# Value product of an attention turned over: values as the stationary operand, heads written in transposed form

## The chip, the cores and the metric

The kernel runs on one core of one Trainium2 chip. The metric is the device time of one execution, in microseconds (us): the median of three runs. Beside it stands one profiled execution, from which every duration below is read.

## The reference

One layer of a hybrid backbone over 128 context tokens and 1024 latent tokens, width 1024: an input projection, three token mixers side by side (mLSTM, HGRN2, grouped-query attention), a gated merge, a SwiGLU FFN and a last RMSNorm. The change is in the attention alone: 8 query heads of 64 values, 2 key/value heads (4 query heads share one). The latent queries see 9 blocks of 128 keys (8 latent, 1 cached), the context queries see one block.

```python
def one(qblk):
    s = jnp.einsum('bqkgd,bskd->bkgqs', qblk, k).astype(jnp.float32) * scale
    p = jax.nn.softmax(s, axis=-1).astype(v.dtype)
    return jnp.einsum('bkgqs,bskd->bqkgd', p, v)
```

## The kernel before, in words

The kernel runs in phases with a barrier of all engines between them (class `Phase`). The attention phase (`attention`) stands between HGRN2 and the merge (`blend`). Each engine has its own program, written out by hand; the order on an engine is the order in the text, and semaphores (`sem[...]`) tie the engines together.

The latent queries are taken in 8 tiles of 128 (`i`), and each tile in two groups, one for each key/value head (`kv`): 16 groups, numbered `n = 2 * i + kv`. A group has 4 query heads of 128 queries, so 512 columns. In a group TensorE does, for each key block `j` of 9:

- `scores` (lines 1594, 1595): two products with 512 moving columns give the scores of 128 keys by 512 queries in one of three PSUM banks. ScalarE takes the exponential of the bank (line 1707) into `pt`.
- `values` (line 1604), two blocks behind the scores: for each of the 4 heads, 128 columns of `pt` (keys by queries) are the stationary operand, and 65 columns of `va` are the moving one: the 64 values of the head and a column of ones, whose product is the sum of the softmax. All land in PSUM bank 7 (`OB`), queries in the partitions, 4 x 65 columns. Since the four heads share a bank, a product with a row of zeros (`nil`, line 1602) opens it ahead of the first block.
- `shift_scores` (line 1581), at `j` 1, 3, 5 and 7: the scores of the next group for one head, 128 queries by 1152 keys in three products, only to find each query's maximum. VectorE takes it with one reduction over 1152 columns (line 1813) and writes its negative (line 1815). The banks of these scores are the same three each time, so TensorE waits for the reduction of head `a - 1` (`mx`) before it writes head `a`.

Between groups TensorE turns the next queries and their maxima (`queries`, line 1523, and `shifts`, line 1528).

When a group's last value product is done, VectorE's `normed` (lines 1819, 1820) takes the reciprocal of the 4 sums of each query and multiplies 4 x 64 columns with it into `y`, then raises `on`. Bank 7 is single: the first value product of the next group (`values` with `j == 0`) waits for that `on`. After `normed` VectorE goes on to `split` the queries of a later group (lines 1778, 1779) and then to the four reductions of the next group.

Once per tile, at `j == 3` of its first group, TensorE's `output` (line 1612) transposes the `y` of the tile before (4 blocks of 128 x 128), ScalarE copies it from PSUM into `yt` (line 1696) and issues the DMA that writes it to DRAM (line 1698). The context tokens go the same way ahead of the loop: lines 1568, 1805 and 1806. `use` numbers the uses of the one PSUM bank for transposes, 5 for each tile.

Of the kernel before, what the change touches and what calls it, by code (L numbers as in the profile page):

```python
# [16 lines left out]
BF16 = mybir.dt.bfloat16  # L17
ALU = mybir.AluOpType
# [1388 lines left out]
def attention(nc, g):  # L1407
# [14 lines left out]
    with Phase(nc, "att") as ph:  # L1422
# [5 lines left out]
        va = ph.sb("va", [P, NK, KV, H1])  # L1428
        nil = ph.sb("nil", [1, G * H1], BF16)
# [17 lines left out]
        rs = ph.sb("rs", [P, KV, G])  # L1447
        mxc, rsc = ph.sb("mxc", [P, AH]), ph.sb("rsc", [P, AH])
        y = ph.sb("y", [P, AH, HD])
# [9 lines left out]
        use = lambda i, k: 2 + 5 * i + k  # L1459

        @block.sync
        def _(sp):
            tok = lambda c, w: g.tok_dram[:, c:c + w].rearrange("(t p) v -> p t v", p=P)
            with nc.allow_non_contiguous_dma(reason="rows of 64 values"):
# [5 lines left out]
                for kv in range(KV):  # L1470
                    src = g.tok_dram[:, C_AV + kv * HD:C_AV + kv * HD + HD]
                    sp.dma_start(va[:, 0:8, kv, 0:HD], src[CTX:T, :].rearrange("(t p) v -> p t v", p=P)).then_inc(sem["kv"], 16)
                    sp.dma_start(va[:, 9, kv, 0:HD], src[0:CTX, :]).then_inc(sem["kv"], 16)
                    sp.dma_start(va[:, 8, kv, 0:HD], io["cache_v"][:, kv * HD:kv * HD + HD]).then_inc(sem["kv"], 16)
# [57 lines left out]
        def _(pe):  # L1532
# [64 lines left out]
            def values(n, kv, j):  # L1597
                pe.wait_ge(sem["ex"], 9 * n + j + 4)
                if j == 0:
                    pe.wait_ge(sem["on"], n + 1)  # L1600

                    pe.matmul(ps[:, OB, 0:G * H1], nil[:, 0:P], nil[:], start=True, stop=False)
                for a in range(G):
                    mm = pe.matmul(ps[:, OB, a * H1:a * H1 + H1], pt[j % 3][:, a * P:a * P + P], va[:, j, kv, :],  # L1604
                                   start=False, stop=j == NT - 1 and a == G - 1)
                mm.then_inc(sem["pv"], 1)

            def output(u, i):
                pe.wait_ge(sem["on"], 2 * i + 1)
                pe.wait_ge(sem["pte"], u)  # L1610
                for t in range(4):
                    mm = pe.transpose(ps[:, PT, t * P:t * P + P],
                                      y[:, 2 * t:2 * t + 2, :].rearrange("p h d -> p (h d)"), g.ident[:])
                mm.then_inc(sem["ptm"], 1)

            def group(i, kv, more):

                n, nkv = 2 * i + kv, 1 - kv
                u = use(i, 0 if kv == 0 else 3)
                pe.wait_ge(sem["pte"], use(i, 0 if kv == 0 else 3))  # L1620
# [6 lines left out]
                for j in range(NT):  # L1627
# [8 lines left out]
                    if j == 3 and kv == 0:  # L1636
                        output(use(i, 1), i)
                if more:
                    shifts(n + 1, nkv, use(i, 2 if kv == 0 else 4))
# [16 lines left out]
            output(use(7, 3), 8)  # L1656

        @block.scalar
        def _(act):
# [22 lines left out]
            act.sem_inc(sem["yout"], 16)  # L1682
# [9 lines left out]
            def output(u, i):  # L1692

                act.wait_ge(sem["ptm"], u + 1)
                act.wait_ge(sem["yout"], 16 * i + 16)
                act.activation(yt[:].rearrange("p t n -> p (t n)"), ps[:, PT, :], ACT.Copy).then_inc(sem["pte"], 1)
                act.wait_ge(sem["pte"], u + 1)
                act.dma_start(g.y_dram[2 * 4 * P:, bass.ds(i * P, P)].rearrange("(t p) n -> p t n", p=P), yt[:]).then_inc(sem["yout"], 16)

            def group(i, kv, more):  # L1700
                n = 2 * i + kv
                if more:
                    queries(use(i, 0 if kv == 0 else 3), 1 - kv)
                for j in range(NT):
# [3 lines left out]
                    if j == 3 and kv == 0:  # L1708
                        output(use(i, 1), i)
                if more:  # L1710
                    shifts(use(i, 2 if kv == 0 else 4), 1 - kv)
# [8 lines left out]
            output(use(7, 3), 8)  # L1720
            act.wait_ge(sem["yout"], 16 * 10)

        @block.vector
        def _(v):
# [76 lines left out]
            r4 = rsc[:].rearrange("p (k a) -> p k a", k=KV)  # L1801
            yk = y[:].rearrange("p (a k) d -> p k a d", k=KV)
            heads = lambda bank: ps[:, bank, 0:G * H1].rearrange("p (a n) -> p a n", a=G)
# [28 lines left out]
            def tile(i, more, more2):  # L1832
                for kv in range(KV):
                    if more:
# [3 lines left out]
                        else:  # L1838
                            v.wait_ge(sem["ptm"], use(i, 3))
# [10 lines left out]
                    normed(2 * i + kv, kv)  # L1850
# [704 lines left out]
```

## Time and profile before

| | |
|---|---|
| median of 3 runs | 2768.97 us |
| lowest, highest | 2766.86, 2769.77 us |
| profiled execution | 2766.86 us, of which its span is 2765.1 us |
| mean granted TensorE clock | 0.954 of 2.4 GHz |
| TensorE busy with matmuls | 2510.4 us (91%) |
| VectorE busy | 1156.7 us (42%) |
| ScalarE busy | 656.3 us (24%) |
| GpSimd busy | 164.1 us (6%) |
| attention phase | about 1261 to 1583 us after the span's start; its 16 groups from 1327 to 1578 |

TensorE's records are those of single passes through its queue: a product of f32 operands that are not in the fast fp32r form leaves two weight loads and two matmuls in the trace. So the 576 value products of line 1604 stand there as 1152 records. The ends of matmuls are modelled and overlap the next start; what a matmul costs in a full queue is the distance from its start to the next start.

### The profile page before, as it was taken

The numbers are of one execution on the slowest core, as the hardware profiler recorded it, in microseconds if no ns is written. First come the engines' busy times: TensorE is split into PE (matmuls) and PEld (weight loads), VectorE is DVE, ScalarE is ACT, GpSimd is POOL, SyncE is SP. The second block draws the span as 40 slices with busy tenths as digits, with TensorE's granted clock in tenths as the row PEclk, the third lists the DMA queues.
The fourth block names the chain that finished last, engine by engine and source line by source line (L and its number), as shares of the span: only waits on it lengthen the run. The fifth ranks groups of instructions, "written<-read, shape, count | busy, mean of one in ns | idle before, by whom it ended". The sixth has DMA issues, their size and how long they took to land. (4 is left out here: it accounts for less than half of the span.)

```text
span 2765.1 us, 41899 instructions
## 1 busy us (share of the span) xinstructions
PE 2510.4 (91%) x17419; PEld 2269.0 (82%) x17419; DVE 1156.7 (42%) x1729; ACT 656.3 (24%) x983; POOL 164.1 (6%) x187
## 2 busy tenths in 40 slices
PE   6799999998799799993999999979999999999991
PEld 2688899991699698883799899769999999999990
DVE  4110000004355355564555445553444544445446
ACT  3211111110233233323344333322111111111101
POOL 0000000000010000002022000011000000000003
PEclk9899999998899899996899999989999999999996
DMA  4322212117444413213000154311111011110004
GB/s 191 126 106 81 79 69 97 73 44 255 171 163 154 156 56 103 96 39 117 12 19 12 41 223 159 114 61 69 46 46 43 25 46 46 46 46 35 18 0 159
DMA packets 94108, 237.69 MB, mean 86 GB/s; under 512 B 16406, under 2 KB 53734, under 8 KB 85162
## 3 DMA queue, kind: packets, MB, share of 16 engines
q1 hardware_dynamic: 61804, 170.05, 17.6%
q10 hardware_dynamic: 28224, 50.81, 4.9%
q0 software_dynamic: 3968, 15.21, 1.6%
q8 instruction: 86, 1.41, 0.2%
q14 instruction: 26, 0.21, 0.0%
HBM read 179.20 MB, written 56.90 MB: 85 GB/s over the span
## 5 line engine op out<-in xcount | busy, mean ns | idle before, releaser
L55 PE MATMUL ps<-ys,wt 128*128 128x384 f32 x2688 | 706.3, 338 | 13.1 <-DVEq L2289 9.1
L55 PEld LDWEIGHTS ps<-ys,wt 128*128 128x128 f32 x2688 | 494.8, 189 | 31.5 <-DVEq L2289 9.5
L2256 DVE TENSOR_TENSOR merged<-merged,ps 128x512 f32<-128x512 f32 x396 | 272.3, 688 | 379.4 <-PE ps L55 375.7
L55 PE MATMUL ps<-xb,wt 128*128 128x384 f32 x1056 | 358.9, 340 | 0.0
L55 PE MATMUL ps<-zb 128*128 128x512 f32 x1188 | 339.9, 395 | 0.9 <-DVE merged L2256 0.3
L323 DVE TENSOR_TENSOR prj_wlo<-prj_raw,prj_whi 128x2048 fp32r<-128x2048 f32 (+1 forms) x21 | 48.0, 2298 | 455.8 <-ACT prj_whi L347 455.8
L55 PEld LDWEIGHTS ps<-zb 128*128 128x128 f32 x1188 | 216.2, 187 | 22.6 <-DVE merged L2256 4.6
L55 PEld LDWEIGHTS ps<-xb,wt 128*128 128x128 f32 x1056 | 198.5, 188 | 17.7
L55 PE MATMUL ps<-prj_whi,h_hi 128*128 128x512 f32 (+1 forms) x432 | 162.3, 376 | 23.5 <-DVE prj_wlo L323 21.1
L55 PE MATMUL ps<-h_hi,prj_whi 128*128 128x384 f32 x480 | 161.4, 336 | 5.9 <-PE ps L55 5.1
L55 PE MATMUL ps<-prj_wlo,h_hi 128*128 128x512 f32 (+1 forms) x432 | 161.5, 374 | 0.0
L55 PE MATMUL ps<-prj_whi,h_lo 128*128 128x512 f32 (+1 forms) x432 | 161.5, 374 | 0.0
L55 PE MATMUL ps<-h_hi,prj_wlo 128*128 128x384 f32 x480 | 160.4, 334 | 0.0
L55 PE MATMUL ps<-h_lo,prj_whi 128*128 128x384 f32 x480 | 160.4, 334 | 0.0
L1604 PEld LDWEIGHTS ps<-att_va,att_pt 128*128 128x128 f32 x1152 | 145.4, 191 | 6.3
L1604 PE MATMUL ps<-att_va,att_pt 128*128 128x65 f32 x1152 | 144.1, 270 | 0.0
L2232 ACT ACTIVATE zb<-zf 128x384 fp32r<-128x384 f32 x66 | 34.7, 526 | 391.4 <-DVE zf L2262 391.4
L1813 DVE TENSOR_REDUCE att_mx<-ps 128x1 f32<-128x1152 f32 x64 | 86.9, 1358 | 77.0 <-PE ps L1581 76.3
L55 PE MATMUL ps<-h_hi,hgr_gwhi 128*128 128x384 f32 x288 | 103.9, 361 | 16.6 <-DVE hgr_gwlo L642 11.9
L55 PEld LDWEIGHTS ps<-prj_whi,h_hi 128*128 128x128 f32 x432 | 81.6, 189 | 39.8 <-issue 24.6
L1707 ACT ACTIVATE att_pt<-ps 128x512 f32<-128x512 f32 x144 | 83.5, 597 | 101.5 <-PE ps L1595 95.8
L2224 ACT ACTIVATE zf<-ps 128x384 f32<-128x384 f32 x66 | 32.5, 492 | 305.1 <-PE ps L55 305.1
(325 smaller groups left out, 3995.9 us busy)
## 6 DMA issues: line engine op xcount, KB each, us to landing
wraw<-in_w_ffn_in SPq DMA_DIRECT2D x22, 1024.0 KB, 5.5
gat_ada<-in_w_ada SPq DMA_DIRECT2D x8, 2048.0 KB, 7.7
xf<-bg_dram POOLq DMA_DIRECT2D x24, 576.0 KB, 4.1
tok_dram<-prj_tst ACTq DMA_DIRECT2D x45, 256.0 KB, 2.0
feat_dram<-prj_fst ACTq DMA_DIRECT2D x20, 576.0 KB, 2.8
zf<-in_w_ffn_out SPq DMA_DIRECT2D x22, 512.0 KB, 12.6
prj_raw<-in_w_tok SPq DMA_DIRECT2D x10, 1024.0 KB, 6.9
prj_raw<-in_w_feat SPq DMA_DIRECT2D x10, 1024.0 KB, 5.0
```

The costliest lines, as they stand in the source:

```text
L55: mm = pe.matmul(out, lhs[a], rhs[b], start=first and n == 0, stop=last and n == 2)
L323: v.tensor_tensor(w[1][wslot][:, at:at + width], raw[slot][:, 0:width], w[0][wslot][:, at:at + width].bitcast(F32), ALU.subtract).then_inc ...
L1604: mm = pe.matmul(ps[:, OB, a * H1:a * H1 + H1], pt[j % 3][:, a * P:a * P + P], va[:, j, kv, :], start=False, stop=j == NT - 1 and a == G - 1)
L1707: act.activation(pt[j % 3][:], ps[:, ST + j % 3, :], ACT.Exp, scale=QS).then_inc(sem["ex"], 1)
L1813: v.tensor_reduce(mx[:, a % 2:a % 2 + 1], ps[:, 0:3, 0:TH], AX.XY, ALU.max).then_inc(sem["mx"], 1)
L2224: act.activation(gate[:, t * TH:t * TH + TH], ps[:, GATE + t, 0:TH], ACT.Silu).then_inc(silu, 1)
L2232: act.activation(a[0][s][:, t * TH:t * TH + TH], gate[:, t * TH:t * TH + TH], ACT.Copy).then_inc(a_hi, 1)
L2256: v.tensor_tensor(dst, dst, ps[:, OUT + u % 2, :], ALU.add).then_inc(added, 1)
```

## The change

The operands of the value product change places. The values become the stationary operand, 128 columns wide: in the plane of key/value head 0 the 64 values stand first and 64 columns of ones behind them, in that of head 1 the ones stand first. The exponentials `pt`, 512 columns (4 heads of 128 queries), become the moving operand. One product for each key block takes the place of four. It leaves in bank 7 the transposed output: 64 partitions hold the output of a head by 512 columns of queries, and the other 64 partitions hold the sum of the softmax, the same in each of them.

`normed` takes the reciprocal of the 64 partitions of sums, 512 columns, and multiplies the 64 partitions of output with it, straight into `yt`, the form in which it goes to DRAM. The tile's two groups fill its upper and lower half. The transposes of `output`, its copy on ScalarE, the product with zeros and the tile `y` are gone. ScalarE issues the DMA alone, at the same place; the multiplication of the next tile's first group waits for it to have landed (`yout`). The context takes the same form. `use` counts 4 uses for each tile.

```diff
-        va = ph.sb("va", [P, NK, KV, H1])
-        nil = ph.sb("nil", [1, G * H1], BF16)
+        va = ph.sb("va", [P, NK, KV, 2, HD])
...
-            gp.memset(va[:, :, :, HD:H1], 1.0).then_inc(sem["const"], 1)
-            gp.memset(nil[:], 0.0).then_inc(sem["const"], 1)
+            for kv in range(KV):
+                gp.memset(va[:, :, kv, 1 - kv, :], 1.0).then_inc(sem["const"], 1)
...
-            for c in range(AH):
-                mm = pe.matmul(ps[:, c // G, c % G * H1:c % G * H1 + H1], ptc[:, c * P:c * P + P], va[:, 9, c // G, :],
+            for kv in range(KV):
+                mm = pe.matmul(ps[:, kv, :], va[:, 9, kv, :, :].rearrange("p a d -> p (a d)"), ptc[:, kv * G * P:(kv + 1) * G * P],
                                start=True, stop=True)
...
                 if j == 0:
                     pe.wait_ge(sem["on"], n + 1)
-
-                    pe.matmul(ps[:, OB, 0:G * H1], nil[:, 0:P], nil[:], start=True, stop=False)
-                for a in range(G):
-                    mm = pe.matmul(ps[:, OB, a * H1:a * H1 + H1], pt[j % 3][:, a * P:a * P + P], va[:, j, kv, :],
-                                   start=False, stop=j == NT - 1 and a == G - 1)
-                mm.then_inc(sem["pv"], 1)
-
-            def output(u, i):
-                pe.wait_ge(sem["on"], 2 * i + 1)
+                pe.matmul(ps[:, OB, :], va[:, j, kv, :, :].rearrange("p a d -> p (a d)"), pt[j % 3][:],
+                          start=j == 0, stop=j == NT - 1).then_inc(sem["pv"], 1)
...
-                for t in range(4):
-                    mm = pe.transpose(ps[:, PT, t * P:t * P + P],
-                                      y[:, 2 * t:2 * t + 2, :].rearrange("p h d -> p (h d)"), g.ident[:])
-                mm.then_inc(sem["ptm"], 1)
...
-            def output(u, i):
-
-                act.wait_ge(sem["ptm"], u + 1)
-                act.wait_ge(sem["yout"], 16 * i + 16)
-                act.activation(yt[:].rearrange("p t n -> p (t n)"), ps[:, PT, :], ACT.Copy).then_inc(sem["pte"], 1)
-                act.wait_ge(sem["pte"], u + 1)
+            def output(i):
+
+                act.wait_ge(sem["on"], 2 * i + 1)
                 act.dma_start(g.y_dram[2 * 4 * P:, bass.ds(i * P, P)].rearrange("(t p) n -> p t n", p=P), yt[:]).then_inc(sem["yout"], 16)
...
             for kv in range(KV):
-                link(v.reciprocal(r4[:, kv], heads(kv)[:, :, HD]))
-                ins = v.tensor_tensor(yk[:, kv], heads(kv)[:, :, 0:HD], r4[:, kv].unsqueeze(2).broadcast_to([P, G, HD]), ALU.mult)
+                link(v.reciprocal(rs[half(kv), :], ps[half(1 - kv), kv, :]))
+                ins = v.tensor_tensor(flat_y[half(kv), :], ps[half(kv), kv, :], rs[half(kv), :], ALU.mult)
                 ins.then_inc(sem["cdone"], 1) if kv else link(ins)
...
-            def normed(n, kv):
-                v.wait_ge(sem["pv"], 9 * n + 12)
-                link(v.reciprocal(rs[:, kv], heads(OB)[:, :, HD]))
-                v.tensor_tensor(yk[:, kv], heads(OB)[:, :, 0:HD], rs[:, kv].unsqueeze(2).broadcast_to([P, G, HD]),
-                                ALU.mult).then_inc(sem["on"], 1)
+            def normed(i, kv):
+                v.wait_ge(sem["pv"], 18 * i + 9 * kv + 12)
+                link(v.reciprocal(rs[half(kv), :], ps[half(1 - kv), OB, :]))
+                if kv == 0:
+                    v.wait_ge(sem["yout"], 16 * i + 16)
+                v.tensor_tensor(flat_y[half(kv), :], ps[half(kv), OB, :], rs[half(kv), :], ALU.mult).then_inc(sem["on"], 1)
```

On TensorE, from the third key block of a tile's first group to the fifth, before (names are output<-inputs, sizes those of the output; `att_nil` is the row of zeros):

```order
L1602 MATMUL ps<-att_nil 128x260
L1604 MATMUL ps<-att_va,att_pt 128x65 x4
L1594 MATMUL ps<-att_qt,att_kthi 128x512
L1595 MATMUL ps<-att_qm,att_ktlo 128x512
L1579 REGISTER_ALU
L1581 MATMUL ps<-att_kthi,att_qt 128x384 x3
L1598 REGISTER_ALU
L1604 MATMUL ps<-att_va,att_pt 128x65 x4
L1612 MATMUL ps<-ident,att_y 128x128 x4
```

and the same stretch now, where the line numbers are those of the changed kernel:

```order
L1600 MATMUL ps<-att_pt,att_va 128x512
L1593 MATMUL ps<-att_qt,att_kthi 128x512
L1594 MATMUL ps<-att_qm,att_ktlo 128x512
L1578 REGISTER_ALU
L1580 MATMUL ps<-att_kthi,att_qt 128x384 x3
L1597 REGISTER_ALU
L1600 MATMUL ps<-att_pt,att_va 128x512
```

One product of 512 columns stands where four of 65 stood, and the product with zeros and the four transposes are gone; nothing else moved.

On VectorE, from the end of one group to the first maximum of the next, before:

```order
L1819 RECIPROCAL att_rs<-ps 128x4
L1820 TENSOR_TENSOR att_y<-ps,att_rs 128x4x64
L1778 CAST att_qpart<-att_qr 128x4x64
L1779 TENSOR_TENSOR att_qpart<-att_qr,att_qpart 128x4x64
L1813 TENSOR_REDUCE att_mx<-ps 128x1
```

and now:

```order
L1797 RECIPROCAL att_rs<-ps 64x512
L1800 TENSOR_TENSOR att_yt<-ps,att_rs 64x512
L1758 CAST att_qpart<-att_qr 128x4x64
L1759 TENSOR_TENSOR att_qpart<-att_qr,att_qpart 128x4x64
L1791 TENSOR_REDUCE att_mx<-ps 128x1
```

The order is the same. The reciprocal covers 512 columns of 64 partitions in place of 4 columns of 128, and the product 512 columns in place of 256.

## Rows read from the trace of the kernel before

**Rows 1.** Stages: the attention loop, then one stretch of it.
```profile
core 0: us, PE busy (x) PEld busy (x) DVE busy (x) ACT busy (x) POOL busy (x), PEclk, DMA share, GB/s
1330.00:1581.00 251.00, 248.58 (x1781) 227.24 (x1779) 132.29 (x214) 103.49 (x180) 35.88 (x42) 1.00 0.05 14
```

**Rows 2.** Timeline where one group ends and the next begins: start, us, engine.
```profile
1375.38 0.61 PE L1523 MATMUL ps<-ident,att_qpart 128*128 128x128 f32 x4
1375.58 0.18 DVE L1819 RECIPROCAL att_rs<-ps 128x4 f32<-128x4 f32 x1 [2.83 <-PE ps L1604]
...
1376.13 0.28 DVE L1778 CAST att_qpart<-att_qr 128x256 fp32r<-128x256 f32 x1
1376.28 0.39 PE L1594 MATMUL ps<-att_qt,att_kthi 128*128 128x512 f32 x1
...
1376.45 0.43 DVE L1779 TENSOR_TENSOR att_qpart<-att_qr,att_qpart 128x256 fp32r<-128x256 f32 x1
1376.51 0.39 PE L1595 MATMUL ps<-att_qm,att_ktlo 65*128 65x512 f32 x1
...
1377.57 1.36 DVE L1813 TENSOR_REDUCE att_mx<-ps 128x1 f32<-128x1152 f32 x1 [0.69 <-PE ps L1581]
...
1377.93 0.28 PE L1602 MATMUL ps<-att_nil 1*128 1x260 bf16 x1
1378.14 1.10 PE L1604 MATMUL ps<-att_va,att_pt 128*128 128x65 f32 x8
1379.05 0.48 PE L1594 MATMUL ps<-att_qt,att_kthi 128*128 128x512 f32 x1
```

**Rows 3.** TensorE's own timeline behind it.
```profile
1379.60 0.69 PE L1581 MATMUL ps<-att_kthi,att_qt 128*128 128x384 f32 x3
1380.13 1.00 PE L1604 MATMUL ps<-att_va,att_pt 128*128 128x65 f32 x8
1380.94 0.48 PE L1594 MATMUL ps<-att_qt,att_kthi 128*128 128x512 f32 x1
...
1389.26 1.90 PE L1604 MATMUL ps<-att_va,att_pt 128*128 128x65 f32 x16
1390.99 0.61 PE L1523 MATMUL ps<-ident,att_qpart 128*128 128x128 f32 x4
```

**Rows 4.** Weight loads of f32 products with 512 columns, at the full clock.
```profile
642.47 0.09 PEld L117 LDWEIGHTS ps<-gat_ada,sc 128*2 128x2 f32 x1 [0.34 <-issue]
642.90 0.09 PEld L117 LDWEIGHTS ps<-gat_ada,sc 128*2 128x2 f32 x1 [0.34 <-issue]
```

**Rows 5.** Groups of VectorE instructions: busy us, mean ns.
```profile
L2256 DVE TENSOR_TENSOR merged<-merged,ps 128x512 f32<-128x512 f32 x396 | 272.3, 688 | 379.4 <-PE ps L55 375.7
L1815 DVE TENSOR_SCALAR att_qpart<-att_mx 128x1 fp32r<-128x1 f32 x64 | 9.8, 154 | 2.2
L1820 DVE TENSOR_TENSOR att_y<-ps,att_rs 128x256 f32<-128x256 f32 x16 | 6.8, 424 | 0.6
L1819 DVE RECIPROCAL att_rs<-ps 128x4 f32<-128x4 f32 x16 | 2.9, 182 | 45.0 <-PE ps L1604 45.0
L1000 DVE RECIPROCAL mls_den<-mls_den 128x6 f32<-128x6 f32 x12 | 2.3, 192 | 0.4
```

**Rows 6.** Timeline: the transposes of the output inside a group.
```profile
1364.95 0.61 PE L1612 MATMUL ps<-ident,att_y 128*128 128x128 f32 x4
1365.32 0.48 PE L1594 MATMUL ps<-att_qt,att_kthi 128*128 128x512 f32 x1
```

**Rows 7.** Timeline: the context's normalisation, then the first transposes of the latent queries.
```profile
1309.40 0.18 DVE L1805 RECIPROCAL att_rsc<-ps 128x4 f32<-128x4 f32 x1 [2.75 <-PE ps L1568]
...
1310.77 1.12 PE L1523 MATMUL ps<-ident,att_qpart 128*128 128x128 f32 x4 [1.41 <-DVE att_y L1806]
```

**Rows 8.** Timeline: the end of the attention phase.
```profile
1577.96 0.18 DVE L1819 RECIPROCAL att_rs<-ps 128x4 f32<-128x4 f32 x1 [2.54 <-PE ps L1604]
...
1579.98 0.39 ACTq L1698 DMA_DIRECT2D y_dram<-att_yt  x1
```

**Rows 9.** Stages of HGRN2 around a fall of the clock; columns as in the first group.
```profile
1049.80:1053.20 3.40, 0.93 (x104) 0.84 (x92) 2.01 (x4) 0.08 (x1) 0.00 (x0) 1.00 1.13 325
1053.40:1056.80 3.40, 3.40 (x15) 3.36 (x15) 2.01 (x4) 1.06 (x1) 0.00 (x0) 0.52 0.60 172
```

More of the change, by code:

```diff
@@ L1446, in attention @@
         mx = ph.sb("mx", [P, 2])
-        rs = ph.sb("rs", [P, KV, G])
-        mxc, rsc = ph.sb("mxc", [P, AH]), ph.sb("rsc", [P, AH])
-        y = ph.sb("y", [P, AH, HD])
+        rs = ph.sb("rs", [P, G * P])
+        mxc = ph.sb("mxc", [P, AH])
         yt = ph.sb("yt", [P, 4, P])
@@ L1456, in attention @@
         SHIFTS = range(0, 3)
-        use = lambda i, k: 2 + 5 * i + k
+        use = lambda i, k: 2 + 4 * i + k
+        half = lambda kv: slice(kv * HD, kv * HD + HD)
         @block.sync
@@ L1471, in _ @@
                     src = g.tok_dram[:, C_AV + kv * HD:C_AV + kv * HD + HD]
-                    sp.dma_start(va[:, 0:8, kv, 0:HD], src[CTX:T, :].rearrange("(t p) v -> p t v", p=P)).then_inc(sem["kv"], 16)
-                    sp.dma_start(va[:, 9, kv, 0:HD], src[0:CTX, :]).then_inc(sem["kv"], 16)
-                    sp.dma_start(va[:, 8, kv, 0:HD], io["cache_v"][:, kv * HD:kv * HD + HD]).then_inc(sem["kv"], 16)
+                    sp.dma_start(va[:, 0:8, kv, kv, :], src[CTX:T, :].rearrange("(t p) v -> p t v", p=P)).then_inc(sem["kv"], 16)
+                    sp.dma_start(va[:, 9, kv, kv, :], src[0:CTX, :]).then_inc(sem["kv"], 16)
+                    sp.dma_start(va[:, 8, kv, kv, :], io["cache_v"][:, kv * HD:kv * HD + HD]).then_inc(sem["kv"], 16)
             for k in range(4):
@@ L1600, in values @@
                     pe.wait_ge(sem["on"], n + 1)
[L1602 to L1614 removed]
+                pe.matmul(ps[:, OB, :], va[:, j, kv, :, :].rearrange("p a d -> p (a d)"), pt[j % 3][:],
+                          start=j == 0, stop=j == NT - 1).then_inc(sem["pv"], 1)
             def group(i, kv, more):
                 n, nkv = 2 * i + kv, 1 - kv
[L1619 to L1620 removed]
+                u = use(i, 2 * kv)
+                pe.wait_ge(sem["pte"], u)
                 if more:
@@ L1635, in group @@
                         values(n, kv, j - 2)
-                    if j == 3 and kv == 0:
-                        output(use(i, 1), i)
                 if more:
-                    shifts(n + 1, nkv, use(i, 2 if kv == 0 else 4))
+                    shifts(n + 1, nkv, u + 1)
                 values(n, kv, NT - 2)
@@ L1655, in _ @@
             group(7, 1, False)
-            output(use(7, 3), 8)
         @block.scalar
@@ L1681, in _ @@
             act.sem_inc(sem["ex"], 3)
-            act.sem_inc(sem["yout"], 16)
             def queries(u, kv):
@@ L1702, in group @@
                 if more:
-                    queries(use(i, 0 if kv == 0 else 3), 1 - kv)
+                    queries(use(i, 2 * kv), 1 - kv)
                 for j in range(NT):
@@ L1708, in group @@
                     if j == 3 and kv == 0:
-                        output(use(i, 1), i)
+                        output(i)
                 if more:
-                    shifts(use(i, 2 if kv == 0 else 4), 1 - kv)
+                    shifts(use(i, 2 * kv + 1), 1 - kv)
             queries(0, 0)
@@ L1719, in _ @@
             group(7, 1, False)
-            output(use(7, 3), 8)
-            act.wait_ge(sem["yout"], 16 * 10)
+            output(8)
+            act.wait_ge(sem["yout"], 16 * 9)
         @block.vector
@@ L1800, in _ @@
             v.wait_ge(sem["comm"], 1)
-            r4 = rsc[:].rearrange("p (k a) -> p k a", k=KV)
-            yk = y[:].rearrange("p (a k) d -> p k a d", k=KV)
-            heads = lambda bank: ps[:, bank, 0:G * H1].rearrange("p (a n) -> p a n", a=G)
+            flat_y = yt[:].rearrange("p t n -> p (t n)")
             for kv in range(KV):
-                link(v.reciprocal(r4[:, kv], heads(kv)[:, :, HD]))
-                ins = v.tensor_tensor(yk[:, kv], heads(kv)[:, :, 0:HD], r4[:, kv].unsqueeze(2).broadcast_to([P, G, HD]), ALU.mult)
+                link(v.reciprocal(rs[half(kv), :], ps[half(1 - kv), kv, :]))
+                ins = v.tensor_tensor(flat_y[half(kv), :], ps[half(kv), kv, :], rs[half(kv), :], ALU.mult)
                 ins.then_inc(sem["cdone"], 1) if kv else link(ins)
@@ L1838, in tile @@
                         else:
-                            v.wait_ge(sem["ptm"], use(i, 3))
+                            v.wait_ge(sem["ptm"], use(i, 2))
                         split(kv, sem["part"])
@@ L1849, in tile @@
                                 norm_b(i + 3, qtab[:, bass.ds(i + 2, 1)].rearrange("p a c d -> p (a c) d"))
-                    normed(2 * i + kv, kv)
+                    normed(i, kv)
             for a in range(G):
```

## The prediction

> **What bounds the kernel now.** I read the stages first, then the timeline at a group's end, then the groups of VectorE instructions. Over the attention loop TensorE is busy 248.58 of 251.00 us at the full granted clock, VectorE 132.29 us and ScalarE 103.49 us [rows 1]. The reader is to see that TensorE is the bound of this stage and that VectorE has time to spare on the whole. But the slack is not spread evenly. At a group's end there is a chain through VectorE: the last value product, the reciprocal, the multiplication, then the split of queries, then the first maximum of the next group. TensorE needs two things from this chain: bank 7 empty for its first value product, and the first maximum taken before it writes the second head's maximum scores. So I ask when each is ready and when TensorE wants it.
>
> I take the start of the query transposes (1375.38) as zero. The reciprocal starts at 0.20. The maximum's reduction starts at 2.19, held by TensorE, not by VectorE ("0.69 <-PE"). TensorE comes to the first value step at 2.55 (the product with zeros at 1377.93), and to the second head's maximum scores at 4.22 (1379.60) [rows 2, 3]. The next group's zero is 1390.99, 15.61 later [rows 3].
>
> **What TensorE saves.** A value step now starts at 1380.13 and the next product at 1380.94: 0.81 us for 8 records [rows 3]. The new step is two records of 512 columns. The same kind, f32 with 512 moving columns, comes every 0.43 us at the full clock (642.47 to 642.90) [rows 4], so the step is 0.86 us: 0.05 more, not less. There the stationary operand has 2 columns and here it has 128, but a weight load of 128 columns fits behind 0.43 us, since today one comes about every 0.1 us. The two score products that follow take 0.55 us behind a value step (1379.05 to 1379.60), and 0.46 us where long products stand ahead (1376.28 to 1376.51 is 0.23 each) [rows 2, 3]. I take 0.46 everywhere, a gain of 0.09.
>
> From 4.22 to the end of the group there are six value steps (+0.30), a last double one (1389.26 to 1390.99, 1.73 now, 1.72 then) and five score pairs (-0.45) [rows 3]: -0.15 us, for 16 groups **-2.4 us**. The transposes of the output cost 0.37 us (1364.95 to 1365.32) [rows 6]; eight of nine stand inside the loop: **-3.0 us**. The product with zeros takes 0.21 us (1377.93 to 1378.14) [rows 2], but at 15 groups it stands where TensorE will wait anyway, so I count it once, with small change, as **-0.5 us**. ScalarE loses 8 copies; it has over half of the loop free, so nothing.
>
> **What VectorE pays.** The multiplication goes from 256 to 512 columns: 0.42 to 0.69 us [rows 5]; half the partitions buys nothing, since the time goes by columns (424 ns at 256, 688 at 512, 1.03 ns a column). The reciprocal goes from 4 to 512 columns, and the trace has no such row. It has 182 ns for 4 columns and 192 ns for 6 [rows 5]. An ordinary instruction of one column takes 154 ns. From below: if a column costs the reciprocal what it costs a product, it takes 0.69 us. From these two rows: the line through them rises 5 ns a column, which gives 162 + 512 x 5 = 2.7 us; from a fixed 154 ns the rise is (182 - 154) / 4 = 7.0 and (192 - 154) / 6 = 6.3 ns, which gives 3.4 to 3.7 us. A rise of 5 to 7 ns a column on both rows speaks against the low end, though the two read from different memories and 10 ns are little to stand on. I take 6.1 ns, **3.3 us**, and keep 0.69 and 3.7 as ends.
>
> The trace's two rows can't tell a longer pipeline from a slower column by themselves, and the Trainium skill (VectorE: DVE Perf Modes, Walkthrough: the 8-slice pipeline in each mode) says that the reciprocal is an iterative divide with a repeat count of 8. If that meant eight cycles for each column, at the 0.96 GHz that the Trainium skill (Trainium Kernel Development and Optimization, NeuronCore Architecture) gives, it would be an estimate of 4.4 us, and the time about 20 us above my forecast; if the count only fills the pipeline, the low end would hold.
>
> Now the chain, from the same zero: reciprocal 0.20 to 3.50, gap 0.03, multiplication to 4.22. TensorE's first value product at 4.30, where it would be ready at 2.55. Its step and a score pair bring it to 5.62. VectorE splits queries meanwhile, 0.75 us (1376.13 to 1376.45 plus 0.43) [rows 2], with gaps from 4.27 to 5.02, reduces from 5.05 to 6.41 (1.36) [rows 2], and TensorE goes on at 6.46 in place of 4.22: **2.24 us later**. That is the maximum of the two waits, not their sum, as both lie on one chain. Behind the waiting value product stand, in TensorE's queue, all later scores, so ScalarE's exponentials wait too and cover nothing. The later three maxima have the same distance to TensorE as before (a reduction of 1.36 us against some 3.1 us between two heads), so nothing more is lost and nothing is caught up.
>
> Groups 1 to 14 pay this: 14 x 2.24 = **+31.4 us**. Group 15 has no queries to turn and no maxima; it comes to its value product after about three score pairs, 1.65 us, and waits until 4.30: **+2.6 us**. In the context, two reciprocals and two multiplications stand in series between 1309.40 and 1310.77 [rows 7], with TensorE waiting for the last: 2 x (3.3 - 0.18) + 2 x (0.69 - 0.42) = **+6.8 us**. At the end, from the last reciprocal to the DMA are 2.02 us now [rows 8], through transposes and copy; then 3.3 + 0.03 + 0.69 + 0.08 = 4.10: **+2.1 us**. The new wait for the output's DMA costs nothing: it is issued at the fourth key block, and is wanted five key blocks later, at over 1.3 us each. The larger memset of ones on GpSimd and the same loads into a wider tile lie in the start of the phase, where TensorE waits for the keys.
>
> Sum: -2.4 - 3.0 - 0.5 + 31.4 + 2.6 + 6.8 + 2.1 = **+37.0 us**. Against the profiled execution, 2766.86 us, that is 2803.9; the median of the runs is 2.1 us above it, so I forecast **2805 us**.
>
> **The rivals.**
>
> *The reciprocal is as quick as a product* (0.69 us). Then the chain is 0.20 + 0.69 + 0.03 + 0.69 + 0.05 + 0.75 + 0.03 + 1.36 + 0.05 = 3.85, TensorE itself comes there at 2.55 + 0.86 + 0.46 = 3.87, and the group gains 0.35 us. 15 x -0.35 - 2.4 - 3.0 + 1.6 for the context - 0.5 at the end = -9.5 us: 2759 us, faster. The place is the same reciprocal, and each us of it is worth 18 us (groups 1 to 15, two in the context, one at the end); from +37.0 at 3.3 us the sum is nought at about 1.25 us. For it: nothing forbids it. Against it: the two rows' rise.
>
> *The reciprocal is slower still*, 4.4 us: 1.1 x 18 = +20, so 2825 us. For it: the rows reach 7 ns a column, no further.
>
> *The clock falls in the new gaps.* TensorE will stand still for some 1.8 us and again for 0.8 us at each group's end. In HGRN2 a stretch with 0.93 us of recorded TensorE work in 3.40 is followed by a stretch at a granted clock of 0.52 [rows 9], which is the lower level, 1.2 GHz. If each of 15 gaps brought one such stretch, it would cost up to half of 3.4 us, 1.7 x 15 = +25 us: 2830 us. Against it: within the gap there is 1.3 us of dense work, and dense work stands on both sides.
>
> *The change does nothing*: the reciprocal near 1.25 us, so that gains and waits cancel: 2769 us. No row points there.
>
> **How the numbers follow.** Forecast, with the reciprocal between 2.7 and 3.8 us and the clock held: 0.63, which is 2794 to 2814. Slower reciprocal: 0.12. Clock falls: 0.11. Quick reciprocal: 0.12. Nothing: 0.02. From 2788 to 2832 lie all but the quick cases and a falling clock on top of a slow reciprocal. About 0.2% (5.5 us) is what a measurement can tell from no change: faster 0.12, same 0.02, slower 0.86.
>
> **What would show it.** In the profile after: a reciprocal of 64x512 at about 3.3 us, x18; the value product as 2 records every 0.43 us; the first value product of a group waiting some 1.8 us for VectorE's multiplication; the second head's maximum scores waiting some 0.8 us for the reduction; about 17.7 us from group to group in place of 15.6; and the granted clock at 1.00 in the loop. A reciprocal under 1.3 us makes the forecast wrong in sign; a value step well over 0.86 us, or a clock below 1.00, makes it too low.

## The result: slower, by more than forecast

| | before | changed |
|---|---|---|
| median of 4 runs, us | 2767.91 (2764.06 to 2769.77) | 2814.74 (2813.04 to 2819.76) |
| span of the profiled execution, us | 2765.1 | 2812.8 |
| its own time, us | 2766.86 | 2814.62 |
| mean granted TensorE clock | 0.954 | 0.947 |

The ratio is 1.0174, with a 95% interval of 1.0156 to 1.0193. The change costs 46.8 us by the medians and 47.7 us by the two profiled spans. The forecast was 2805 us, so the sign was foreseen and 9.7 us were not.

In the changed kernel the names have new lines: L1522 turns the queries, L1593 and L1594 are the two score products of a key block, L1580 is the maximum scores, L1600 the value product, L1797 the reciprocal and L1800 the multiplication (L1783 and L1784 for the context), L1758 and L1759 split the queries, and L1791 reduces the maximum.

The groups of VectorE instructions in the changed kernel come first (busy us, mean ns of one, then the idle time before them). They answer to [rows 5].

```profile
L1797 DVE RECIPROCAL att_rs<-ps 64x512 f32<-64x512 f32 x16 | 53.7, 3355 | 43.4 <-PE ps L1600 43.4
L1800 DVE TENSOR_TENSOR att_yt<-ps,att_rs 64x512 f32<-64x512 f32 x16 | 11.0, 689 | 1.2
L1783 DVE RECIPROCAL att_rs<-ps 64x512 f32<-64x512 f32 x2 | 6.7, 3354 | 2.9 <-PE ps L1567 2.9
L1791 DVE TENSOR_REDUCE att_mx<-ps 128x1 f32<-128x1152 f32 x64 | 86.8, 1357 | 67.4 <-PE ps L1580 66.9
```

The reader sees the new price in the first row: 3355 ns for 512 columns, where 182 ns stood for 4. It is paid 18 times, 16 in the loop and 2 in the context.

What TensorE waits for in the same phase of the changed kernel, from 1330 to 1626 us (us in total, times, longest):

```profile
PE ps L1600 <- DVE att_yt L1800: 28.7, 15, 2.9
PE ps L1580 <- DVE att_mx L1791: 3.9, 9, 0.5
```

Neither wait stood in the loop before: there TensorE was busy 248.58 of 251.00 us [rows 1]. Now the timeline at the end of a group that shows no fall of the clock; it answers to [rows 2, 3].

```profile
1387.21 0.60 PE L1522 MATMUL ps<-ident,att_qpart 128*128 128x128 f32 x4
1387.41 3.36 DVE L1797 RECIPROCAL att_rs<-ps 64x512 f32<-64x512 f32 x1 [2.80 <-PE ps L1600]
...
1389.45 0.40 PE L1594 MATMUL ps<-att_qm,att_ktlo 65*128 65x512 f32 x1
...
1390.91 0.68 DVE L1800 TENSOR_TENSOR att_yt<-ps,att_rs 64x512 f32<-64x512 f32 x1
1391.52 0.28 DVE L1758 CAST att_qpart<-att_qr 128x256 fp32r<-128x256 f32 x1
1391.74 1.10 PE L1600 MATMUL ps<-att_pt,att_va 128*128 128x512 f32 x2 [1.89 <-DVE att_yt L1800]
1391.83 0.43 DVE L1759 TENSOR_TENSOR att_qpart<-att_qr,att_qpart 128x256 fp32r<-128x256 f32 x1
1392.17 1.35 DVE L1791 TENSOR_REDUCE att_mx<-ps 128x1 f32<-128x1152 f32 x1
...
1393.58 0.80 PE L1580 MATMUL ps<-att_kthi,att_qt 128*128 128x384 f32 x3 [0.28 <-DVE att_mx L1791]
1394.21 1.02 PE L1600 MATMUL ps<-att_pt,att_va 128*128 128x512 f32 x2
...
1404.92 0.60 PE L1522 MATMUL ps<-ident,att_qpart 128*128 128x128 f32 x4
```

The chain of the forecast is there link by link. The first value product waits 1.89 us for the multiplication, then the second head's maximum scores wait a little for the reduction, and the next group begins 17.71 us after this one, where it was 15.61 [rows 2, 3]. The group that begins at 1404.92 runs otherwise:

```profile
1409.35 1.10 PE L1600 MATMUL ps<-att_pt,att_va 128*128 128x512 f32 x2 [1.81 <-DVE att_yt L1800]
...
1411.43 1.23 PE L1580 MATMUL ps<-att_kthi,att_qt 128*128 128x384 f32 x3 [0.51 <-DVE att_mx L1791]
1412.47 1.91 PE L1600 MATMUL ps<-att_pt,att_va 128*128 128x512 f32 x2
...
1424.38 0.60 PE L1522 MATMUL ps<-ident,att_qpart 128*128 128x128 f32 x4
```

It takes 19.46 us. The value step at 1412.47 is recorded with 1.91 us, where the same step of the group before, at 1394.21, had 1.02. The stages of that place say why (busy us of TensorE, weight loads, VectorE, ScalarE and GpSimd, then the granted clock, DMA share and GB/s):

```profile
1408.40:1411.80 3.40, 1.94 (x5) 1.05 (x6) 3.00 (x6) 0.60 (x1) 0.00 (x0) 0.96 0.00 0
1411.80:1415.20 3.40, 3.40 (x8) 2.18 (x8) 1.51 (x2) 0.00 (x0) 0.00 (x0) 0.53 0.27 77
1415.20:1418.60 3.40, 3.40 (x12) 2.04 (x12) 1.51 (x2) 1.41 (x3) 0.00 (x0) 1.00 0.00 0
1330.00:1626.00 296.00, 261.27 (x880) 160.25 (x880) 184.81 (x217) 101.27 (x175) 35.89 (x42) 0.93 0.04 12
```

Behind a stretch in which TensorE was busy 1.94 of 3.40 us, the granted clock is 0.53, which is the lower level, 1.2 GHz, and then it is back at 1.00. Over the whole loop it is 0.93, where it was 1.00 [rows 1]; without the first group, which begins at the lower clock in both kernels, it is 0.94.

The whole difference, from the starts of the query transposes in the two timelines:

| stretch | before | changed | difference |
|---|---|---|---|
| context's reciprocal to first transposes of the queries | 1.37 | 8.25 | +6.9 |
| first whole group of the loop | 17.88 | 16.73 | -1.15 |
| the 13 groups behind it | 205.42 | 243.81 | +38.4 |
| last query transposes to last reciprocal | 28.79 | 32.31 | +3.5 |
| last reciprocal to its DMA | 2.02 | 4.11 | +2.1 |
| everything behind the phase | 1185.12 | 1183.23 | -1.9 |

That sums to 47.8, against 47.7 in the spans; 0.1 less stands ahead of the phase, and the stretch between the context and the first whole group is the same in both (15.10 and 15.09). Of the 13 groups, three have the length 17.69 to 17.71 and ten have 18.62 to 19.46. At 17.70 each the 13 would take 230.1 us, 24.7 more than before. The other 13.7 us are in the ten groups with a fall of the clock, 1.37 us each.

Not every such gap brings a fall. In the changed kernel the clock fell in ten of 15 gaps. It held in three of the 13 groups, and in the last two groups of the loop, the last of which waits longest, 2.86 us. The first two stages lie at the gap of the undisturbed group above, the last two at the gap of the last group:

```profile
1388.00:1391.40 3.40, 1.85 (x9) 1.09 (x7) 3.26 (x2) 2.02 (x4) 0.00 (x0) 1.00 0.00 0
1391.40:1394.80 3.40, 2.79 (x10) 1.66 (x10) 2.63 (x6) 0.60 (x1) 0.00 (x0) 1.00 0.00 0
1611.50:1614.90 3.40, 0.54 (x3) 0.28 (x2) 3.37 (x3) 0.96 (x2) 0.00 (x0) 1.00 0.01 2
1614.90:1618.30 3.40, 3.40 (x11) 1.78 (x11) 3.40 (x4) 1.20 (x2) 0.00 (x0) 1.00 0.00 0
```

A stretch with 1.85 us of work, and one with 0.54, left the clock at 1.00, while one with 1.94 came ahead of a fall. What decides between them is not shown by these runs.

The two ends of the phase show the other terms of the forecast; they answer to [rows 7, 8].

```profile
1309.27 3.36 DVE L1783 RECIPROCAL att_rs<-ps 64x512 f32<-64x512 f32 x1 [2.88 <-PE ps L1567]
...
1317.52 1.12 PE L1522 MATMUL ps<-ident,att_qpart 128*128 128x128 f32 x4 [8.28 <-DVE att_yt L1784]
...
1625.46 3.35 DVE L1797 RECIPROCAL att_rs<-ps 64x512 f32<-64x512 f32 x1 [1.48 <-PE ps L1600]
...
1629.57 0.39 ACTq L1678 DMA_DIRECT2D y_dram<-att_yt  x1
```

### The profile page after: what moved, and what is told of

Same layout as the page of the kernel before. It is cut to its first block and busy times, and to the rows that moved or that the text cites. A ratio compares the mean times of both kernels' runs of the same rounds, so it can differ in the third digit from the quotient of the medians.

```text
span 2812.8 us, 40023 instructions
## 1 busy us (share of the span) xinstructions
PE 2517.3 (89%) x16491; PEld 2195.2 (78%) x16491; DVE 1217.7 (43%) x1729; ACT 652.1 (23%) x974; POOL 165.6 (6%) x187
## 5 line engine op out<-in xcount | busy, mean ns | idle before, releaser
L55 PEld LDWEIGHTS ps<-xb,wt 128*128 128x128 f32 x1056 | 198.4, 188 | 17.7
L1600 PE MATMUL ps<-att_pt,att_va 128*128 128x512 f32 x288 | 154.6, 629 | 28.7 <-DVE att_yt L1800 28.7
L1791 DVE TENSOR_REDUCE att_mx<-ps 128x1 f32<-128x1152 f32 x64 | 86.8, 1357 | 67.4 <-PE ps L1580 66.9
L1593 PE MATMUL ps<-att_qt,att_kthi 128*128 128x512 f32 x144 | 103.4, 718 | 0.0
```

Of the source, the lines that this page charges most:

```text
L55: mm = pe.matmul(out, lhs[a], rhs[b], start=first and n == 0, stop=last and n == 2)
L1593: pe.matmul(out, kt[0][:, kv, at], qt[kv][:], start=True, stop=False)
L1600: pe.matmul(ps[:, OB, :], va[:, j, kv, :, :].rearrange("p a d -> p (a d)"), pt[j % 3][:], start=j == 0, stop=j == NT - 1).then_inc(sem["pv ...
L1791: v.tensor_reduce(mx[:, a % 2:a % 2 + 1], ps[:, 0:3, 0:TH], AX.XY, ALU.max).then_inc(sem["mx"], 1)
```

## The experiments

The theory was: the reciprocal of 512 columns costs some 2.1 us for each group through the chain at its end, and the falls of the clock in the gaps that it opens cost another 14 us in all. The rivals were that something else of the new form (the value product, the wider multiplication, a queue) costs part of it, and that the falls have another cause than the gaps. The kernel before had a median of 2766.6 us beside the first four runs and 2766.5 us beside the last three.

**Without the reciprocal.** Both reciprocals, in the groups and in the context, become copies of the same shape, so the outputs are not divided by their sums.

```diff
-link(v.reciprocal(rs[half(kv), :], ps[half(1 - kv), OB, :]))
+link(v.tensor_copy(rs[half(kv), :], ps[half(1 - kv), OB, :]))
```

> The changed kernel with each reciprocal (64x512, in the groups and in the context) replaced by a copy of the same 512 columns, so the outputs of the attention are not divided by their sums. Theory (the loss is the reciprocal's 3.36 us on the chain at a group's end, and the clock falls that follow from the wait): no wait before the first value product, granted clock 1.00 in the loop, groups every 15.1 us where before had 15.6 and 16.0, time 2759 us, under the kernel before. Rival (the value product of 512 columns, or the new wait for the output's DMA, costs TensorE time by itself): groups stay over 16 us and the time over 2780 us.

Measured: 2757.29 us (2753.04 to 2762.74), ratio 0.9969 [0.9957, 0.9981]. The group of copies:

```profile
L1797 DVE COPY att_rs<-ps 64x512 f32<-64x512 f32 x16 | 11.0, 688 | 43.4 <-PE ps L1600 43.4
```

The stage of the loop behind its first group, with the columns of [rows 1]:

```profile
1345.00:1560.00 215.00, 214.81 (x798) 135.82 (x796) 129.69 (x200) 90.88 (x158) 35.88 (x42) 1.00 0.05 15
```

The groups take 15.02 and 15.18 us by turns, and the clock stays at 1.00. This one instruction thus carries the whole loss: with 0.69 us in its place the new form is 9.3 us quicker than the kernel before. It is the case of the first rival, a quick reciprocal, priced at 2759 us in the prediction.

**The old form with a long reciprocal.** The kernel before, with one more reciprocal of 64x512 in its chain at the end of a group, on data that nobody needs.

```diff
 link(v.reciprocal(rs[:, kv], heads(OB)[:, :, HD]))
+link(v.reciprocal(xr[0:HD, :], kt[0][0:HD, 0, 0:G * P].bitcast(F32)))
```

> The kernel before, with one more reciprocal of 64x512 (from SBUF into a tile that nobody reads) between its own reciprocal and its multiplication in the 16 groups. Theory: the reciprocal costs the same in the old form, since the chain is the same: second head's maximum scores at 6.46 us after the query transposes in place of 4.22, groups of 17.85 and 18.25 us without a fall of the clock, +37 us, and about +14 us more from falls of the clock in the gaps: 2815 to 2822 us. Rival (the wait comes from the turned-over product, or from reading PSUM): under 2785 us.

Measured: 2889.15 us (2856.07 to 2893.38), ratio 1.041 [1.0343, 1.0477]. This missed by some 70 us. The group of the added instruction:

```profile
L1821 DVE RECIPROCAL att_xr<-att_kthi 64x512 f32<-64x512 f32 x16 | 53.5, 3345 | 0.6
```

Stages of the loop, and in the last row the loop as a whole:

```profile
1466.20:1480.00 13.80, 12.06 (x54) 10.54 (x54) 7.61 (x9) 3.98 (x8) 0.00 (x0) 0.69 0.07 19
1480.00:1495.10 15.10, 15.10 (x64) 14.52 (x64) 3.02 (x4) 2.96 (x5) 0.00 (x0) 0.50 0.00 0
1495.10:1512.85 17.75, 17.51 (x112) 15.72 (x113) 12.89 (x18) 6.57 (x11) 5.99 (x7) 0.90 0.06 16
1330.00:1690.00 360.00, 342.67 (x1749) 312.01 (x1747) 180.91 (x227) 104.19 (x178) 35.89 (x42) 0.71 0.03 10
```

Groups in which the clock was at or near the full level take 17.7 and 18.3 us, as expected for the chain. Of the others, seven take 27.3 to 29.7 us and one 21.2, since the clock, once fallen, stays at the lower level for 24 to 55 us. In the second stage TensorE is busy the full 15.10 us at 0.50. At that level a value step of the old form takes 1.56 us, by the starts of the step and of the product behind it in TensorE's timeline, where it takes 0.81 [rows 3]:

```profile
1480.71 1.80 PE L1605 MATMUL ps<-att_va,att_pt 128*128 128x65 f32 x8
1482.27 0.77 PE L1595 MATMUL ps<-att_qt,att_kthi 128*128 128x512 f32 x1
```

What followed is that the chain explains the undisturbed groups in either form, and that the clock had to be tested by itself, with both forms.

**The gap filled, new form.** The changed kernel, with products into a free bank ahead of the two waits, so that TensorE works while it would stand still. Their results are not used.

```diff
+def fill(times):
+    for _ in range(times):
+        pe.matmul(ps[:, PT, :], kt[0][:, 0, 0:P], kt[0][:, 0, 0:G * P], start=True, stop=True)
 ...
 if j == 0:
+    fill(7)
     pe.wait_ge(sem["on"], n + 1)
 ...
+if a == 1:
+    fill(1)
 shift_scores(n + 1, nkv, a)
```

> The changed kernel with 7 products of 512 columns into the bank for transposes, which nobody reads, ahead of the wait for the emptied bank, and 1 ahead of the second head's maximum scores. Theory (the excess of 13.7 us over 17.70 us a group is the clock, which falls in the gaps): clock 1.00 throughout the loop, all groups 17.7 us, time 12 us under the changed kernel (13.7 less 1.5 for the first group, which has no gap), about 2802 us. Rival (the longer groups have another cause, and the lower clock only accompanies them): groups of 18.6 to 19.5 us stay, time 2815 us or more.

Measured: 2803.34 us (2802.58 to 2804.16), ratio 1.0134 [1.0117, 1.0151]. The stage of the loop:

```profile
1345.00:1610.00 265.00, 259.04 (x952) 163.15 (x950) 176.33 (x206) 95.05 (x165) 35.82 (x42) 1.00 0.04 12
```

The place of the gap in TensorE's timeline (seven added products, then the value product):

```profile
1406.00 1.77 PE L1598 MATMUL ps<-att_kthi 128*128 128x512 f32 x7
1407.87 1.12 PE L1605 MATMUL ps<-att_pt,att_va 128*128 128x512 f32 x2
```

More work on TensorE, and 11.4 us less time. The 13 groups are 17.70 and 17.84 us and the clock is 1.00 all through this stage, so the ten long groups were due to falls of the clock that the gaps brought. That 11.4 us came back and not 13.7 is mostly the filling itself: the first group, which has no gap, takes 18.44 us in place of 16.73. So 2803.3 is a little more than remains of the change without the clock: 2814.7 less 13.7 is 2801.0, and the forecast for that case was 2805.

**The gap filled, old form.** The same filling in the kernel of the second experiment.

```diff
 link(v.reciprocal(rs[:, kv], heads(OB)[:, :, HD]))
+link(v.reciprocal(xr[0:HD, :], kt[0][0:HD, 0, 0:G * P].bitcast(F32)))
 ...
+    fill(7)
     pe.wait_ge(sem["on"], n + 1)
 ...
+if a == 1:
+    fill(1)
 shift_scores(n + 1, nkv, a)
```

> The kernel before with the extra reciprocal of 64x512 in each group, as measured before at 2889 us, and now the gap filled as in the run that filled the changed kernel's gap: 7 products of 512 columns ahead of the wait for the bank and 1 ahead of the second head's maximum scores. Theory (of the +122 us of that run only some 37 are the wait, and the rest is the clock, which falls in the gap and, with value products of 65 columns, stays at the lower level for a group or more): clock 1.00 in the loop, groups of 17.85 and 18.25 us, about 2806 us. Rival (the long reciprocal costs the old form more by itself, for instance by TensorE's waits in other places): over 2840 us with a clock near 1.00.

Measured: 2811.12 us (2808.39 to 2813.57), ratio 1.0158 [1.0143, 1.0174]. The groups take 17.70 and 18.25 us, and the loop is at the full clock up to its last group:

```profile
1345.00:1605.00 260.00, 258.15 (x1747) 229.01 (x1746) 167.40 (x215) 95.04 (x167) 35.82 (x42) 1.00 0.04 12
```

In the last group the filling is shorter than the wait, of which 1.04 us are left, and there the clock falls and stays down to the end of the loop:

```profile
1603.80:1622.40 18.60, 18.58 (x81) 17.34 (x80) 8.63 (x6) 3.58 (x6) 0.00 (x0) 0.53 0.00 0
```

From the last query transposes to the last reciprocal it is 41.64 us (1580.78 to 1622.42), 12.9 more than in the kernel before, where the chain accounts for some 4.8 (2.24 and 2.6 in the prediction). So about 8 us of this execution are the clock still, and with the 1.8 us by which the filling lengthens the first group (19.65 against 17.88) they more than cover the 5 us over what was expected. The filling brought back 78 of the 122.6 us that the second experiment lost, and the clock's share of them is larger by what is left in the last group. The old form was hurt far more by it than the new one (at least 78 us against 11).

**The bank freed by a copy.** A rival for a repair: since TensorE waits for bank 7, copy it out in 0.69 us and take the reciprocal from the copy.

```diff
-link(v.reciprocal(rs[half(kv), :], ps[half(1 - kv), OB, :]))
+v.wait_ge(sem["mul"], 2 * i + kv + 1)
+v.tensor_copy(ob[:], ps[:, OB, :]).then_inc(sem["on"], 1)
+v.wait_ge(sem["on"], 2 * i + kv + 2)
+link(v.reciprocal(rs[half(kv), :], ob[half(1 - kv), :]))
 ...
-v.tensor_tensor(flat_y[half(kv), :], ps[half(kv), OB, :], rs[half(kv), :], ALU.mult).then_inc(sem["on"], 1)
+v.tensor_tensor(flat_y[half(kv), :], ob[half(kv), :], rs[half(kv), :], ALU.mult).then_inc(sem["mul"], 1)
```

> The changed kernel with bank 7 copied to SBUF (128x512, about 0.69 us) ahead of the reciprocal; the copy frees the bank for TensorE, while reciprocal and multiplication keep their place on VectorE. Theory (both waits of TensorE lie on one chain, so only its end counts): the wait for the bank goes and the wait for the first maximum grows to over 3 us; the chain ends at 7.2 us in place of 6.46, groups of 18.5 us without falls of the clock, and the time 5 to 15 us over the changed kernel, 2820 to 2830 us. Rival (the two waits cost each for itself): 15 waits of 1.85 us go, and the time falls by 15 to 28 us, to 2787 to 2800 us.

Measured: 2830.4 us (2827.18 to 2833.43), ratio 1.0234 [1.0217, 1.0251]. The timeline at the end of a group:

```profile
1407.75 0.60 PE L1523 MATMUL ps<-ident,att_qpart 128*128 128x128 f32 x4
1407.95 0.69 DVE L1800 COPY att_ob<-ps 128x512 f32<-128x512 f32 x1 [2.80 <-PE ps L1601]
...
1408.68 3.35 DVE L1802 RECIPROCAL att_rs<-att_ob 64x512 f32<-64x512 f32 x1
...
1410.21 1.02 PE L1601 MATMUL ps<-att_pt,att_va 128*128 128x512 f32 x2
...
1414.86 1.20 PE L1581 MATMUL ps<-att_kthi,att_qt 128*128 128x384 f32 x3 [3.16 <-DVE att_mx L1793]
```

The value product now waits for nothing (1410.21, 2.46 behind the transposes), and all of the loss stands at the next wait, 3.16 us for the first maximum, longer than before by the copy. The three undisturbed groups of the 13 take 18.40 to 18.45 us. In the other ten the clock falls here too, and they take 19.95 to 20.10, so a fall costs 1.6 us here; that puts the time at the upper end of what was expected. Freeing the bank is worth nothing while the reciprocal stays ahead of the maximum in VectorE's queue. This shows that the two waits hang on one chain, and that only its end counts.

**The reciprocal in the slack.** So the reciprocal must leave the chain. Bank 7 is copied out, and the reciprocal of the copy is cut into pieces that stand behind the maxima of the next group, where VectorE waits for TensorE anyway. Tile 0 stands outside the loop for this.

```diff
+def evacuate(i, kv):
+    v.wait_ge(sem["pv"], 18 * i + 9 * kv + 12)
+    v.wait_ge(sem["mul"], 2 * i + kv + 1)
+    v.tensor_copy(ob[:], ps[:, OB, :]).then_inc(sem["on"], 1)
+def part(kv, at):
+    link(v.reciprocal(rs[half(kv), at], ob[half(1 - kv), at]))
 ...
 for a in range(G):
     shift(2 * i + kv + 1, 1 - kv, a)
     ...
+    if before and (kv == 0 or a == 0):
+        part(old, slice(a * P, a * P + P))
+if before and kv:
+    part(old, slice(P, G * P))
 ...
+times(i if kv else i - 1, old)
+evacuate(i, kv)
```

> The changed kernel with bank 7 copied to SBUF at the group's end (0.69 us), which frees it, and the reciprocal of that group taken one group later, behind the maxima: four pieces of 128 columns (one behind each head) in one half of the groups, one of 128 and one of 384 behind the last head in the other. The DMA of a tile goes out one group later. The context and the last group are as in the changed kernel. Theory (the reciprocal costs only by its place on the chain): no wait over 0.2 us for the bank, clock 1.00, groups of 15.1 us as with the copy in place of the reciprocal; 2757.3 + 5.3 for the context + 2.7 at the end + 1 to 2 for the last group = about 2767 us, the same as the kernel before. If a column of the reciprocal costs the same at every width, the pieces take 0.95 and 2.55 us. Rival (VectorE's total work counts as well): groups over 16 us, over 2780 us.

Measured: 2766.09 us (2760.21 to 2772.13), ratio 0.9997 [0.9988, 1.0007]. Groups of VectorE instructions, the pieces of the reciprocal and the copy:

```profile
L1803 DVE RECIPROCAL att_rs<-att_ob 64x128 f32<-64x128 f32 x35 | 33.1, 947 | 1.1
L1803 DVE RECIPROCAL att_rs<-att_ob 64x384 f32<-64x384 f32 x7 | 17.8, 2548 | 0.2
L1800 DVE COPY att_ob<-ps 128x512 f32<-128x512 f32 x15 | 10.4, 692 | 11.0 <-PE ps L1601 10.3
```

The stage of the loop:

```profile
1345.00:1570.00 225.00, 225.00 (x834) 142.88 (x833) 187.43 (x248) 95.27 (x165) 35.90 (x42) 1.00 0.05 15
```

TensorE is busy all of the loop at the full clock, and a group takes 15.02 us, no more than without a reciprocal at all. VectorE does more than in the changed kernel, and its work costs nothing, as it is off the chain. What is left against the first experiment is 8.8 us by the medians and 10.9 by the profiled spans. In the profiled executions nearly all of it stands in the context (5.3 us) and at the end (2.0 ahead of the last reciprocal, or of the copy in its place, and 2.8 from there on). Three reciprocals at 3.36 instead of copies at 0.69 are 8.0 of this, and the last one starts late.

**And the context as it was.** The same, with the old form for the context alone, whose value product has 8 heads but happens only once: reciprocals of 4 columns, transposes into bank 7.

```diff
-for kv in range(KV):
-    mm = pe.matmul(ps[:, kv, :], va[:, 9, kv, :, :] ..., ptc[:, kv * G * P:(kv + 1) * G * P],
+for c in range(AH):
+    mm = pe.matmul(ps[:, kv, c % G * H1:c % G * H1 + H1], ptc[:, c * P:c * P + P], ...
-    link(v.reciprocal(rs[half(kv), :], ps[half(1 - kv), kv, :]))
+    link(v.reciprocal(mxc[:, 4 * kv:4 * kv + 4], heads(kv)[:, :, HD * (1 - kv)]))
```

> The kernel with the reciprocals in the slack, and the context by the old form: 8 value products of 65 columns, a reciprocal of 4 columns for each key/value head, four transposes into bank 7 while TensorE waits for a maximum, and a copy on ScalarE. Theory: the context's 6.9 us go and the 1.6 us of copies in the run with copies go too; 2760 to 2761 us, 6 us under the kernel before. Rival (the start of the latent queries hangs on something else, such as the transposes and the copy): 2764 us or more.

Measured: 2758.05 us (2754.83 to 2763.14), ratio 0.9971 [0.9959, 0.9983]. That is 2 to 3 us below what was expected, 8.4 us under the kernel before and 8.0 under the last one; it beats both kernels of this case. The stage of its loop:

```profile
1345.00:1560.00 215.00, 215.00 (x801) 136.86 (x800) 180.56 (x242) 91.34 (x159) 35.90 (x42) 1.00 0.05 15
```

VectorE is busy 180.56 of 215 us here, 84% against 53% in the kernel before (132.29 of 251.00), and the kernel is quicker. From the context's first reciprocal to TensorE it is 1.37 us again. The end still pays for its long reciprocal; it starts there some 2.4 us later than its bank is full, and to close that gap was not tried.

## Why the prediction was right, and where it was not

**TensorE's savings: as forecast.** A value step and its score pair take 1.33 us where 1.32 was said. With the clock held, a group behind its two waits takes 11.34 us, with 11.24 forecast. That the form is worth 8 to 9 us as long as its reciprocal is cheap or off the chain is shown by the first experiment (2757.3, with 2759 forecast for that case) and by the last.

**The reciprocal: as forecast.** 3.3 us was taken between 0.69 and 3.7, and 3.355 was measured. The slope that decided it was 6.1 ns a column, chosen between the 5 to 7 that rows of 4 and 6 columns allow, which lie 10 ns apart. Three lengths now give it: (2548 - 947) / 256 = 6.25 ns, with 146 ns fixed, which gives 3346 for 512 columns against 3345 measured from SBUF and 3355 from PSUM. The same line gives 171 and 184 ns for 4 and 6 columns, where 182 and 192 stand in [rows 5]; so the fixed part is a little off at the short end, and the estimate was good partly by luck. The Trainium skill (VectorE: DVE Perf Modes, Walkthrough: the 8-slice pipeline in each mode) speaks of a repeat count of 8, and the estimate of 4.4 us that the prediction made of it by eight cycles a column isn't borne out: 6.25 ns is six cycles at the 0.96 GHz of the Trainium skill (Trainium Kernel Development and Optimization, NeuronCore Architecture). That it is a slow column and not only a long pipeline is borne out.

**The chain, and its maximum in place of a sum: as forecast.** TensorE comes to the second head's maximum scores at 6.37 us behind the query transposes; 6.46 was said. The fifth experiment described (the bank freed by a copy) shows the same by moving the wait: 0 and 3.16 in place of 1.89 and 0.28. Within the chain two sizes were off and cancelled. The first value product starts at 4.53, not 4.30, because the reciprocal took 0.06 more, and 0.11 and 0.07 more lie between reciprocal and multiplication and behind the latter than the 0.03 and 0.08 taken from shorter instructions. The second wait is 0.28 to 0.51, not 0.8. TensorE comes to it later, as its value product starts later, and VectorE makes up for part of its delay: the split starts at 1391.52, before the record of the multiplication ends, and the reduction at 4.96 behind the transposes, not 5.05. An undisturbed group is 17.71, with about 17.7 forecast; that it agrees to the hundredth is partly these two misses.

**Context and end: as forecast.** +6.9 against +6.8, and +2.1 against +2.1. The last stretch from the query transposes to the last reciprocal is +3.5; the terms for it were 2.24 + 2.6 for two groups, less 0.3 and 0.4 of savings, so 4.1. The term that is off there is one of the 14 waits of 2.24: in the last group but one VectorE has no queries left to split, and its first reduction starts 4.31 us behind the query transposes, not 4.96. The first whole group is 1.15 us shorter than before, where 0.15, 0.37 for the transposes and the 0.5 for the product with zeros were to be saved, and 1.9 us less stand behind the phase, in code that the change doesn't touch; that wasn't followed up. With 0.3 less in the 13 groups these make 3.0 us, which, taken from the 13.7 of the clock, leave the 10.7 us between the +37.0 of the sum and the +47.7 of the profiled spans.

**The clock: wrong.** The step that failed is "the granted clock at 1.00 in the loop". The rival of the falling clock was named, with 0.11, and set aside because "within the gap there is 1.3 us of dense work, and dense work stands on both sides". Neither saved it: the clock fell in ten of the 13 groups, in the one shown after a stretch with 1.94 us of TensorE work in 3.40. That it held in five of the 15 gaps was not foreseen either, and isn't explained. The row against the argument was there, in [rows 9], where the fall came behind a stretch with 0.93 us of work. The prediction brought no row for a stretch between that and a full one in which the clock had held; forecasting 1.00 took the better end of that span without one. The price of it was also off, but on the safe side: 1.7 us for each of 15 gaps, 25 in all, against 1.37 for each of ten, 13.7. The long groups come in two sizes, 0.9 to 1.0 and 1.5 to 1.8 us over the others, so only in a part of them does a fall cost the half of 3.40 us that was taken. In the run with the gaps filled 11.4 us came back and 2803.3 was left; without the 13.7 us of the falls the changed kernel would be at 2801.0. So the rest of the forecast was 2 to 4 us too high. The measured 2814.7 lies between the forecast and this rival's 2830, inside the range of 2788 to 2832 but outside the 2794 to 2814 that the forecast alone was given.

**What the prediction didn't see** is that a gap like this one would have cost the old form at least 78 us through the clock, instead of 11. For the change it made no difference; for anyone who lengthens VectorE's chain in the old kernel it is the larger danger.

## What to carry to other kernels

When a product is turned over, count what its normalisation becomes in columns, not in elements: 4 columns of 128 partitions became 512 columns of 64, and an instruction of 0.18 us became one of 3.36. If such an instruction stands on a chain at a loop's seam, don't make the seam's waits shorter one by one; cut the instruction in pieces and put them where its engine waits for another, also when that engine then does more work. A new gap in TensorE's work of 2 us or so, the size of those here, is to be priced twice, once as a wait and once as a fall of the clock that may follow it; filling it with products that nobody needs is a quick test of the second price.

## What the hardware showed that was not expected

- VectorE's reciprocal takes 146 ns and 6.25 ns for each column (947 ns at 128, 2548 at 384, 3355 at 512), where a product or copy of 512 columns takes 0.69 us. It is the same from PSUM as from SBUF (3355 and 3345 ns), with 64 partitions in all of these. The product takes as long with 64 partitions (689 ns) as with 128 (688 ns).
- How soon the clock came back was not the same in the two forms. With products of 512 columns for the values it was back at 1.00 in the stretch behind the one at 0.53. With eight products of 65 columns for each value step it stayed at the lower level for 24 to 55 us, even in a stage where TensorE was recorded busy for 15.10 of 15.10 us. Of the five returns behind a fall in the loop of the second experiment, four stand 2.5 to 3.6 us behind a group's query transposes, among score products and ahead of the group's first value step. The two kernels differ in their value steps and in what belongs to them (transposes, evacuation); which property of the short products matters was not tested apart.
- Idle time in TensorE cost more than useless work: eight products more in a group made the kernel 11.4 us quicker in the new form, and 78 us in the old form with the long reciprocal.
